# Shared keys and values as products of split halves, with the norm in front writing its activations in two parts

## The edit

The norm n2 now writes the activations of the shared keys and values as a pair, `hkv[0]` (hi, by ACT, from the PSUM bank) and `hkv[1]` (lo, by DVE, bank x gain - hi), and the kv stage goes through `split_stage` with that pair. The leading part of the first weight piece is made by ACT inside the norm (`kv_first`, `hi_only`). Inside the norm, ACT's and DVE's order of the two kinds of copy is turned round. The rest of the program is as before, with line numbers shifted by 1 before the kv stage and by -5 behind it.

```diff
@@ -983,12 +983,12 @@
                         for c in range(KD):
                             if in_parts or c % 2:
                                 act.wait_ge(turned, c + 1)
+                            if c % 2:
+                                for gname, g0, dst in plain:
+                                    act.activation(dst[:, c, :], ps[:, c, 0:S], ACT.Copy, scale=col(gname, g0 + c))
                             for gname, g0, (hi, lo) in in_parts:
                                 act.activation(hi[:, c, :], ps[:, c, 0:S], ACT.Copy, scale=col(gname, g0 + c))\
                                     .then_inc(led, 1)
-                            if c % 2:
-                                for gname, g0, dst in plain:
-                                    act.activation(dst[:, c, :], ps[:, c, 0:S], ACT.Copy, scale=col(gname, g0 + c))
 
                     @block.vector
                     def _(dve):
@@ -1001,14 +1001,15 @@
                             dve.tensor_scalar(scaled[:, 0, half], src[:, 0, half], root[:, 0:1], None, ALU.mult)\
                                 .then_inc(scaled_v, 1)
                         for c in range(KD):
-                            if c % 2 == 0:
-                                dve.wait_ge(turned, c + 1)
-                                for gname, g0, dst in plain:
-                                    dve.tensor_scalar(dst[:, c, :], ps[:, c, 0:S], col(gname, g0 + c), None, ALU.mult)
                             for n, (gname, g0, (hi, lo)) in enumerate(in_parts):
                                 dve.wait_ge(led, c * len(in_parts) + n + 1)
                                 dve.scalar_tensor_tensor(lo[:, c, :], ps[:, c, 0:S], col(gname, g0 + c),
                                                          hi[:, c, :].bitcast(F32), ALU.mult, ALU.subtract)
+                            if c % 2 == 0:
+                                if not in_parts:
+                                    dve.wait_ge(turned, c + 1)
+                                for gname, g0, dst in plain:
+                                    dve.tensor_scalar(dst[:, c, :], ps[:, c, 0:S], col(gname, g0 + c), None, ALU.mult)
 
                     @block.tensor
                     def _(pe):
@@ -1795,7 +1796,7 @@
                 sq=sb("kn_sq", [P, 3, NT, G, HD], on=on, side="right"),
                 st=sb("kn_st", [P, 3, 2, NT, G], on=on, side="right"))
 
-        def shared_kv(sh, hkv, keys):
+        def shared_kv(sh, hkv, kv_first, keys):
             with ExitStack() as on2:
                 kv, flat = keys["kv"], keys["flat"]
                 pair = sb("cmp_pairs", [P, 2, G, S], on=on2)
@@ -1814,15 +1815,9 @@
 
                 u0 = unit["kv"]
 
-                def produce(pe, j, bank):
-                    if j == 0:
-                        stream.arrived(pe, u0)
-                    if j == 2 + NT:
-                        stream.arrived(pe, u0 + 1)
-                    if j < 2:
-                        return feature_chunk(pe, u0, j * P, P, bank[:, 0:S], src=hkv)
-                    second, t = divmod(j - 2, NT)
-                    return token_tile(pe, u0 + second, 0 if second else 2 * P, 2 * P, t, bank[:, 0:2 * P], src=hkv)
+                units = [(u0, 0, [(j, "feature", j * P, P, None, True, True) for j in range(2)] +
+                          [(2 + t, "token", 2 * P, 2 * P, t, True, True) for t in range(NT)]),
+                         (u0 + 1, 0, [(2 + NT + t, "token", 0, 2 * P, t, True, True) for t in range(NT)])]
 
                 def consume(eng, j, bank, chain, vector):
                     if j < 2:
@@ -1836,8 +1831,8 @@
                     second, t = divmod(j - 2, NT)
                     return copy(eng, vector, kv[:, t, second * 2 * P:(second + 1) * 2 * P], bank[:, 0:2 * P])
 
-                stage("kv", 2 + 2 * NT, produce, consume, on_vector=lambda j: j < 2 or j % 2 == 0,
-                      uses={u0: 1 + NT, u0 + 1: 1 + 2 * NT})
+                split_stage("kv", units, consume, None, pair=hkv, depth=2, given=kv_first,
+                            on_vector=lambda j: j < 2 or j % 2 == 0)
 
 
         def queries_and_keys(sh, keys, q, gates, mq, qT, mqT, dist):
@@ -3854,11 +3849,12 @@
         with ExitStack() as on:
             sh = shared_buffers(on)
             with ExitStack() as on2:
-                hkv = sb("hkv", [P, KD, S], on=on2)
-                norm("n2", x, [("kv_norm", 0, hkv), ("mix_norm", KD, hT)], roots=next_roots)
+                hkv = [sb("hkv_" + s, [P, KD, S], F32R, on=on2) for s in ("hi", "lo")]
+                kv_first = ahead_of("kv", unit["kv"], on2, 2, hi_only=True)
+                norm("n2", x, [("kv_norm", 0, hkv), ("mix_norm", KD, hT)], early=kv_first, roots=next_roots)
                 held = on2.enter_context(ExitStack())
                 keys = key_buffers(held)
-                shared_kv(sh, hkv, keys)
+                shared_kv(sh, hkv, kv_first, keys)
                 held = held.pop_all()
             w_first = nsa_layer(sh, ahead, keys, held)
         block_mlp(1, w_first)
```

## The program it belongs to

```python
def build_shared_kv(x, kv_norm, w_kv_shared, k_gain, cmp_pos, cmp_w1, cmp_w2):
    b, s, _ = x.shape
    h = rmsnorm(x, kv_norm)
    kv = (h @ w_kv_shared).reshape(b, s, 6, NSA_KV_GROUPS, HEAD_DIM)
    kc = rmsnorm(compress(kv[:, :, 0], cmp_pos[0], cmp_w1[0], cmp_w2[0]), k_gain[0])
    vc = compress(kv[:, :, 1], cmp_pos[1], cmp_w1[1], cmp_w2[1])
    ...
```

## Where the time went without the edit

| | |
|---|---|
| time, median of 3 runs | 1743.31 us (1741.89 to 1744.06) |
| the profiled execution: its own time | 1741.16 us |
| its span, first to last instruction | 1739.3 us |
| mean granted TensorE clock | 0.983 of full speed |
| PE busy | 1648.5 us, 95% |
| DVE busy | 901.8 us, 52% |
| ACT busy | 604.3 us, 35% |
| norm stage n2 | 327.65 to 332.73 us |
| kv stage, PE's first product to ACT's last copy | 333.03 to 355.85 us |
| first instruction of the stage behind it | 356.24 us |

### Its profile

One profiled execution on the slowest core, in us unless ns is written; L12 is line 12 of the kernel. 1 busy time (PEld: TensorE's weight loads), 2 busy tenths in 40 slices (PEclk: granted clock), 3 DMA queues, 4 the chain that ended last, 5 costly groups with the idle time before them and its releaser, 6 DMA issues. The chain is left out here.

```text
span 1739.3 us, 31099 instructions
## 1 busy us (share of the span) xinstructions
PE 1648.5 (95%) x13391; PEld 1178.5 (68%) x13391; DVE 901.8 (52%) x1454; ACT 604.3 (35%) x888; POOL 49.0 (3%) x61
## 2 busy tenths in 40 slices
PE   8999999897899999999988999899999999999996
PEld 5968888765688887978976975487644444444442
DVE  3656665447776655886765876645642121112112
ACT  3335444135654443342014755434321111111111
POOL 1000000000000000022200000000000000000000
PEclk9999999998999999999999999999999999999999
DMA  9536554142365554310004531553799999999994
GB/s 338 186 129 215 190 190 163 61 155 98 142 235 188 186 190 145 128 49 15 5 3 161 180 134 49 206 190 124 275 376 424 426 427 427 427 428 426 426 427 195
DMA packets 102765, 380.00 MB, mean 218 GB/s; under 512 B 10076, under 2 KB 20559, under 8 KB 89451
## 3 DMA queue, kind: packets, MB, share of 16 engines
q1 hardware_dynamic: 102080, 377.91, 56.2%
q0 software_dynamic: 352, 0.15, 0.0%
q10 hardware_dynamic: 203, 0.04, 0.0%
HBM read 376.94 MB, written 1.14 MB: 217 GB/s over the span
## 5 line engine op out<-in xcount | busy, mean ns | idle before, releaser
L1580 DVE TENSOR_TENSOR mlp_w_lo<-weight_slots,mlp_w_hi 128x2048 fp32r<-128x2048 f32 x60 | 134.8, 2288 | 40.6 <-ACT mlp_w_hi L1530 40.6
L3577 DVE TENSOR_TENSOR moe_hidT<-moe_silu,ps 128x256 f32<-128x256 f32 x32 | 13.5, 421 | 229.7 <-ACT moe_silu L3531 229.7
L3489 PE MATMUL ps<-moe_slots,moe_h 128*64 128x512 f32 x480 | 126.8, 593 | 1.2 <-DMA moe_slots<-in_w_exp_up 1.2
L1530 ACT ACTIVATE mlp_w_hi<-weight_slots 128x2048 fp32r<-128x2048 f32 x60 | 111.5, 1907 | 38.9 <-PE ps L140 38.9
L3489 PE MATMUL ps<-weight_slots,moe_h 128*64 128x512 f32 x432 | 119.7, 593 | 3.2 <-DMA weight_slots<-in_w_exp_up 2.5
L138 PE MATMUL ps<-mlp_w_hi,mlp_hid_hi 128*128 128x512 f32 x256 | 100.8, 394 | 1.7 <-DVE mlp_hid_lo L1593 1.7
L140 PE MATMUL ps<-mlp_w_hi,mlp_hid_lo 128*128 128x512 f32 x256 | 99.8, 390 | 0.0
L139 PE MATMUL ps<-mlp_w_lo,mlp_hid_hi 128*128 128x512 f32 x256 | 99.6, 389 | 0.0
L1485 PE MATMUL ps<-mlp_h_near,mlp_w_hi 128*128 128x512 f32 x256 | 90.5, 396 | 0.0
L1485 PE MATMUL ps<-mlp_h_far,mlp_w_hi 128*128 128x512 f32 x256 | 90.3, 392 | 0.0
L3529 ACT ACTIVATE moe_grown<-ps 128x512 f32<-128x512 f32 x32 | 19.1, 598 | 201.3 <-PE ps L3489 201.3
(11 more groups left out here) (681 smaller groups left out, 4136.1 us busy)
## 6 DMA issues: line engine op xcount, KB each, us to landing
weight_slots<-in_w_in SPq DMA_DIRECT2D x20, 2048.0 KB, 7.8
weight_slots<-in_w_up SPq DMA_DIRECT2D x16, 2048.0 KB, 8.5
weight_slots<-in_w_down SPq DMA_DIRECT2D x16, 2048.0 KB, 7.8
moe_slots<-in_w_exp_down SPq DMA_DIRECT2D x15, 2048.0 KB, 26.0
moe_slots<-in_w_exp_gate SPq DMA_DIRECT2D x15, 2048.0 KB, 24.5
moe_slots<-in_w_exp_up SPq DMA_DIRECT2D x15, 2048.0 KB, 22.6
weight_slots<-in_w_exp_gate SPq DMA_DIRECT2D x13, 2048.0 KB, 22.1
weight_slots<-in_w_exp_up SPq DMA_DIRECT2D x12, 2048.0 KB, 22.1
```

The lines of the kernel that those rows point to most:

```text
L1530: act.activation(piece_slot(w_split[0], jj), raw_piece(jj), ACT.Copy).then_inc(w_hi, 1)
L1580: dve.tensor_tensor(piece_slot(w_split[1], jj), raw_piece(jj), piece_slot(w_split[0], jj).bitcast(F32), ALU.subtract).then_inc(w_lo, 1)
L3489: mm = pe.matmul(ps[side(kind), 0, :], h_sel[:, k, :], w[kind][:, k, :], start=(k == 0), stop=(k == KD - 1))
```

## Expected

Copies were taken to bound the norm and TensorE the kv stage, where VectorE would become last. Norm +3.1, stage -0.2, clock +1.7 sum to +4.6 on a median of 1743.3: 1747.9 us, range 1742.5 to 1751.

## Measured

The edit hardly moved the run time (+0.3%).

| | before | changed |
|---|---|---|
| median of 20 runs | 1742.23 us (1738.84 to 1747.52) | 1748.02 us (1742.91 to 1751.08) |
| ratio to before, 95% interval | | 1.003 (1.0023 to 1.0038) |
| span of the profiled execution | 1739.3 us | 1747.1 us |
| mean granted TensorE clock there | 0.983 | 0.982 |
| norm n2, first dummy matmul to last copy | 5.06 us | 8.12 us |

The change costs 4.0 to 6.6 us (the interval times 1742). Both kernels' runs scatter by some 8 us from lowest to highest, so the single profiled span, 7.8 us longer, is no measure of the change; the stages inside it are a better one.

The account below looks back on a forecast made before the run.

Parts of the forecast that it names:

- rival C: Kv stage's head: TensorE at 1.2 GHz until about 343 us, 1.7 us more; +6.3 in all, 1749.6 us; chance 0.22.
- two terms of the clock: Low clock at the kv stage's head, about 1.3 us against 1.5 before, and in the next stage, +1.7 us.
- Step 1: Norm n2: ends 3.1 us later, 1.5 waiting for ScalarE and 1.6 for four extra VectorE instructions.
- Step 2: Kv stage: about -3.2 us of TensorE product time, so TensorE ends where it did, near 355.3 us.
- Step 3: Kv stage's end: VectorE becomes last, reading jobs 0 and 1 late; stage ends at 358.7, +2.9 us net.
- Step 4: Next stage: TensorE, idle 3.6 us before it, meets a low clock over its first products, +1.7 us.
- Step 5: Earlier release of the next stage's weight transfers and the norm's turned copy order: each costs 0.

Follow-up runs that it names:

- e7: The changed kernel's norm with its weight split, put before the kv stage of the kernel before; ratio to before 1.0022 (1.0011 to 1.0034).
- e6: The changed kernel with the first weight piece split in the kv stage instead of in the norm; ratio to before 1.0024 (1.0015 to 1.0033).
- e2: The changed kernel with 16 dummy matmuls on TensorE in the norm; ratio to before 1.0023 (1.0011 to 1.0035).
- e1: The changed kernel with split buffers of three pieces instead of two in the kv stage; ratio to before 1.0015 (1.0002 to 1.0027).
- e3: The changed kernel with 16 dummy matmuls behind TensorE's last product of the kv stage; ratio to before 1.0035 (1.0024 to 1.0047).
- e4: The kernel before with three extra, unused VectorE subtractions at the end of the kv stage; ratio to before 1.0018 (1.0007 to 1.0029).
- e5_depth3_warm: The changed kernel with split buffers of three pieces and 16 dummy matmuls in the norm; ratio to before 0.9995 (0.9985 to 1.0005).

## Afterwards

### Why the prediction was right

It forecast 1747.9 us and slower; measured are 1748.02 us and a ratio of 1.003. As the median of before is 1742.23 over 20 runs and not the 1743.31 of three, the change cost 5.8 us by the medians where I had 4.6. That the point value is met within 0.1 us is luck: the base was 1.1 us too high and the change 1.2 us too small. By the count (6.65 us) the profiled execution is nearer to rival C, the long low stretch at the head, with its +6.3; steps 1 and 3 were right as told, and two terms of the clock were too small.

*Step 1, the norm, +3.1 us:* 3.06 measured (e7 alone gives the same). Both parts are right too: VectorE's first copy from PSUM starts 3.33 us behind the norm's start where it started 1.83 (the wait, 1.5), and from there to the norm's end are 4.79 us where there were 3.23 (the four instructions, 1.6). e6 adds what the wait is made of: without the weight split the first remainder starts at 2.33 us, so the split is 1.0 us of it, and 0.5 us remain because VectorE has to wait for ScalarE's first leading part in any case. A dependency between two engines has a price of its own.

*Step 2, TensorE's products:* the pace was right (121 records in 14.5 us, 0.120 each), the stretch at low clock was not. I took one of 3.3 us with rival C beside it; the profiled run had the long one, until 342.7 us, and so did e7. e2 prices it at 2.2 us up to the compression's start in the profiled runs. The prediction's "about 1.3 us" is a term that was mis-sized.

*Step 3, VectorE becomes last:* shown by e1. The wait was ScalarE's for TensorE (4.70 us for line 140), the reads began at 354.07 where I had 352, later by the norm's later start in that run (0.9 us) and the longer low clock. The tail behind TensorE's last product was 3.3 us long, where the forecast has 3.2.

*Step 4, the idle TensorE:* the mechanism is shown by e3, where the compression returns to 3.59 us, and by e4, where an idle of 3.84 us alone brings the low clock into the old kernel. The size was 2.75 us in the changed kernel's profile and 1.7 in e4 and e2, against 1.7 forecast, so this term was too small as well; how much of the compression the low stretch covers differs from run to run.

*Step 5, edits at nothing:* the query products behind run as before, 34.37 us of 35.10.

By the stages the forecast was +3.1, -0.2 and +1.7 and the profile has +3.06, +0.95 and +2.75. What the profiled run lost beyond the forecast is clock in the main, in the two places named. In the kv stage 24 records ran at the low clock and not 12, which is some 1.2 us, and the few tenths left over (the pace, the hand-over, slightly shorter reads) nearly cancel. The low clock in the kernel before is itself from one execution (e4 had none at that place), so how much of it the change adds in the median of many isn't known. By the Trainium skill ("FP8 and Floating Point Precision", TensorE Precision Notes), which counts four passes for a float32 product, three parts should cost three quarters of one. This trace does not agree: the rows had 83%, and the changed kernel's 0.120 us a record gives 84% of the 0.427.

### What to carry to other kernels

A cheaper product is worth nothing until the engine that ends the stage is known: here some 3.4 us of TensorE work were saved (20.96 us in e4_before_tail against 17.53 in e2_warm_norm, both at full clock) and a wait in the list of another engine, which the saving itself did not touch, decided the end. When work is added to an in-order list, look for the first wait ahead of each read that used to be hidden; one more buffer place removed this one. And price an idle of TensorE twice, once for its length and once for the clock behind it.

### What the hardware showed

- Idle stretches of TensorE of 2.1 to 2.9 us were followed by a low clock in three places of the kernel before, but not each time: behind 2.80 us in e4_before_tail, at the same place of the program, the clock stayed at 1.0. Idle stretches of 3.6 to 6.3 us were followed by it in every run here that had them. How long it lasts isn't fixed by the idle: 3.2 us in one place, 6.7 in another; in stage `xbc`, behind 2.92 us in both kernels, it was 6.7 us before and half of that in the changed one (957.3 to 960.5 us, granted clock 0.50); and in the compression it took 1.7 us in e4_before_tail and 2.75 in the changed kernel, behind nearly the same idle (3.84 and 3.59 us).
- The parts of the program ahead of the stages in question and behind them aren't constant: the norm starts between 327.24 us (e5_depth3_warm) and 330.01 (e7_norm_only), and e3, e4 and e7, where it starts last, ran at 1.2 GHz from 37 to 40 us, which the others did not; from the first query product to the end the profiled runs have 1378.2 us (e4_before_tail) to 1387.2 us (e5_depth3_warm), though nothing was changed there. That is why gains of 2 us in a stage are read in its own timeline and only weakly in the time.
